# A decoder step on one core: pages laid out channel-major for the compression, convolution sums kept in PSUM, page rests on GpSimd

**Trace summary.** The page is one execution under the profiler, slowest core; times in us unless marked ns, Lnnn a source line. Parts: engine busy times, 40 slices in busy tenths (PEclk is TensorE's granted clock), DMA queues, the critical chain, the costliest instruction groups (busy, mean ns, idle before and its releaser), DMA issues.

```text
span 1706.4 us, 31569 instructions
## 1 busy us (share of the span) xinstructions
PE 1638.6 (96%) x11163; PEld 1515.7 (89%) x11163; DVE 1094.4 (64%) x2050; ACT 695.4 (41%) x1060; POOL 228.4 (13%) x339
## 2 busy tenths in 40 slices
PE   8999999899999969999999999999997988999997
PEld 7999999788788769999999999999765658999997
DVE  6666555688879777666555566655576565766644
ACT  5333343455555554333333333334464443433222
POOL 0000004054445300000000100000242540000000
PEclk9999999799999979999999999999798899999999
DMA  5445456143434543443458444345506983444342
GB/s 187 150 151 194 139 174 219 66 137 115 136 99 136 213 167 138 152 152 128 150 176 232 155 149 148 133 150 182 173 1 214 299 279 124 148 147 147 125 153 99
DMA packets 70999, 266.09 MB, mean 156 GB/s; under 512 B 11611, under 2 KB 32476, under 8 KB 55674
## 3 DMA queue, kind: packets, MB, share of 16 engines
q1 hardware_dynamic: 54378, 203.39, 34.7%
q0 software_dynamic: 16224, 57.48, 10.6%
q10 hardware_dynamic: 320, 4.19, 1.1%
HBM read 261.37 MB, written 12.64 MB: 161 GB/s over the span
## 4 chain that ended last, share of the span: by engine, by line
PE 90%; DVE 3%; issue 2%; ACT 2%; DMA 2%; POOLq 1%; POOL 0%; SPq 0%; DVEq 0%; ACTq 0%
PE PSA L564 25%; PE PSA L565 25%; PE PSA L566 25%; PE PSA L668 3%; PE PSA L948 2%; PE PSA L856 1%; PE PSA L896 1%; DMA G_f<-in_cache_kv 1%; PE PSA L916 1%; PE PSA L865 1%; PE PSA L883 1%; PE PSA L699 1%; PE PSA L698 1%; PE PSA L749 1%; POOLq L352 1%
## 5 line engine op out<-in xcount | busy, mean ns | idle before, releaser
L564 PE MATMUL PSA<-H_f32r,S_f32r 128*128 128x320 f32 (+1 forms) x2080 | 684.8, 329 | 18.5 <-DVE H_f32r L1583 9.6
L566 PE MATMUL PSA<-H_f32r,S_f32r 128*128 128x320 f32 (+1 forms) x2080 | 669.9, 322 | 0.0
L565 PE MATMUL PSA<-H_f32r,S_f32r 128*128 128x320 f32 x1824 | 566.6, 311 | 0.0
L1445 DVE TENSOR_TENSOR S_f32r<-W,S_f32r 128x2048 fp32r<-128x2048 f32 (+1 forms) x177 | 362.8, 2049 | 109.2 <-ACT S_f32r L1081 100.7
L564 PEld LDWEIGHTS PSA<-H_f32r,S_f32r 128*128 128x128 f32 x2080 | 395.2, 190 | 30.0 <-issue 17.5
L1081 ACT ACTIVATE S_f32r<-W 128x2048 fp32r<-128x2048 f32 (+1 forms) x177 | 303.3, 1714 | 254.7 <-PE PSA L566 254.2
L566 PEld LDWEIGHTS PSA<-H_f32r,S_f32r 128*128 128x128 f32 x2080 | 394.9, 190 | 12.0
L565 PEld LDWEIGHTS PSA<-H_f32r,S_f32r 128*128 128x128 f32 x1824 | 345.1, 189 | 0.5
L565 PE MATMUL PSA<-G_f32r,S_f32r 128*128 128x320 f32 (+1 forms) x960 | 321.2, 335 | 0.0
L1114 ACT ACTIVATE tmp<-tmp 128x320 f32<-128x320 f32 x96 | 45.3, 472 | 441.5 <-DVE tmp L1520 441.5
L564 PE MATMUL PSA<-G_f32r,S_f32r 128*128 128x320 f32 x704 | 218.1, 310 | 0.0
(11 more groups left out here) (249 smaller groups left out, 1411.0 us busy)
## 6 DMA issues: line engine op xcount, KB each, us to landing
W<-in_w_up SPq DMA_DIRECT2D x87, 1024.0 KB, 4.8
W<-in_w_down SPq DMA_DIRECT2D x64, 704.0 KB, 4.0
W<-in_w_pw SPq DMA_DIRECT2D x12, 1024.0 KB, 5.1
G_f<-in_cache_kv POOLq DMA_DIRECT2D x96, 128.0 KB, 4.6
G_f<-in_cache_keys SPq DMA_DIRECT2D x64, 128.0 KB, 3.3
W<-in_win_cache SPq DMA_DIRECT2D x16, 512.0 KB, 7.7
S_f<-in_cache_keys SPq DMA_DIRECT2D x64, 128.0 KB, 2.9
out_win_sample<-in_state_kv_win POOLq DMA_DIRECT2D x1, 8064.0 KB, 9.3
```

The lines of the kernel that those rows point to most:

```text
L564: pe.matmul(out, w[0], x[0], start=start, stop=False)
L565: pe.matmul(out, w[0], x[1], start=False, stop=False)
L566: return pe.matmul(out, w[1], x[0], start=False, stop=stop)
L1445: dve.tensor_tensor(lo, raw, hi, ALU.subtract).then_inc(m["lo_ready"], 1)
```

**Starting point.**

- Time, median of 3 runs: 1708.36 us (1706.05 to 1710.19)
- The profiled execution's own time: 1708.13 us
- Its span in the profile: 1706.4 us
- Busy in the span: TensorE matmul (PE): 1638.6 us (96%)
- VectorE (DVE): 1094.4 us (64%)
- ScalarE (ACT): 695.4 us (41%)
- GpSimd (POOL): 228.4 us (13%)
- Mean granted TensorE clock, share of full speed: 0.965

**Computes.**

```python
def conv_module(h, prev, w_pw1, w_dw, b_dw, ln_g, ln_b, w_pw2):
    a, b = jnp.split(h @ w_pw1, 2, axis=-1)
    v = a * jax.nn.sigmoid(b)
    full = jnp.concatenate([prev.astype(v.dtype), v], axis=1)
    c = lax.conv_general_dilated(full, w_dw[:, None, :].astype(full.dtype), (1,), 'VALID',
                                 dimension_numbers=('NWC', 'WIO', 'NWC'),
                                 feature_group_count=D_MODEL) + b_dw
    cf = c.astype(F32)
    mu = jnp.mean(cf, axis=-1, keepdims=True)
    var = jnp.mean(jnp.square(cf - mu), axis=-1, keepdims=True)
    n = ((cf - mu) * lax.rsqrt(var + EPS) * ln_g.astype(F32) + ln_b.astype(F32)).astype(c.dtype)
    return jax.nn.silu(n) @ w_pw2, full[:, full.shape[1] - (CONV_W - 1):]

def compress(rows, w1, b1, w2, b2, pe):
    B, T = rows.shape[:2]
    n16 = T // CMP_STRIDE
    ch = rows[:, :n16 * CMP_STRIDE].reshape(B, n16, CMP_STRIDE, N_KV, HEAD_DIM)
    first = jnp.einsum('bnsgd,sdh->bngh', ch, w1[:CMP_STRIDE])
    second = jnp.einsum('bnsgd,sdh->bngh', ch, w1[CMP_STRIDE:])
    z = first[:, :-1] + second[:, 1:] + (b1 + jnp.einsum('sd,sdh->h', pe, w1))
    return jax.nn.gelu(z) @ w2 + b2
```

**Modification.** The host lays the two compressed branches of each cached page out with channels first, as 2 halves of 128 partitions by 256 numbers (pairs of rows j, branch, and 8 positions by 4 groups), so a page half lands in SBUF with the channels on the partitions. The transposes and the gathering are dropped: the halves are loaded by plain transfers of 128 KB with page numbers from registers, those of sequence 0 from GpSimd's queue, the others from SyncE's. A step is now one tile j with both branches (1024 numbers a partition): ScalarE writes its high part straight from the loaded page into one of four buffers, GpSimd subtracts it from the page for the rest, TensorE does twelve products. VectorE keeps the convolution alone, with its sums in PSUM (five banks), sample and prompt parts in turn. The loops over sequences are unrolled. The first conversions of the compression weights and the first page tiles stand between the last two pw1 slabs, and the first products among the constants of the first layer. The channel mean is asked for after the fifth tile of the last sequence, and the centring, the squares and their sum are done in two wide halves; the scaling goes two channel tiles at a time.

```diff
+        csumP = PSA[:, 4:8, :].rearrange("p b (h t) -> p (b h) t", h=2)
+        csumS = PS[3].rearrange("p (k t) -> p k t", k=KT)
+        cen = area(GF, 0, KT, T)
+        cen_sq = area(GF, KT * T, KT, T)
...
+        STG = [area(GF, 4720 + u * 4096, NPAGE, 4, 2, 32) for u in range(2)]
...
+        RTh = [area(rowsR, u * RTB, 2, RT) for u in range(3)] + [area(HR, D, 2, RT)]
+        RTl = [area(GR, 12912 + u * RTB, 2, RT) for u in range(2)] + [area(HR, D + u * RTB, 2, RT) for u in (1, 2)]
...
+        def load_half(eng, u, g, ns, loaded):
+
+            for k, n in enumerate(ns):
+                eng.dma_start(STG[u][:, 4 * g + k, :, :, :].rearrange("p j c x -> p (j c x)"),
+                              compressed[bass.ds(n, 1), u, :, :].rearrange("a p x -> p (a x)")).then_inc(loaded, 16)
...
+            def cached_halves():
+                sp.wait_ge(m["conv_rows"], 4)
...
+                for b in range(1, NB):
+                    ns = [page_numbers(sp, b, g) for g in range(NGRP)]
+                    for u in range(2):
+                        sp.wait_ge(m["rt_ready"], KT * (b - 1) + 4 * u + 4)
+                        for g in range(NGRP):
+                            load_half(sp, u, g, ns[g], gathered[u])
...
-            pairs = cache.rearrange("n t (h c) g d -> (n t h) (c g d)", h=2)
-            with pool.Fori(0, NB) as b:
-                for u in range(2):
-                    pool.wait_ge(half_used[u], b + 1)
-
-                    pool.tensor_copy(cslot[:, 8 * u:8 * u + 8], cidx[:, bass.ds(b * CS + 8 * u, 8)]) \
-                        .then_inc(m["slot_ready"], 1)
...
-                    for s in range(8):
-                        pool.indirect_dma_start(
-                            out=STG[u][:, s, :], out_offset=None, in_=pairs,
-                            in_offset=bass.IndirectOffsetOnAxis(ap=cslot[:, 8 * u + s:8 * u + s + 1], axis=0)) \
-                            .then_inc(gathered[u], 16)
-
+            for u in range(2):
+                for g in range(NGRP):
+                    load_half(pool, u, g, page_numbers(pool, 0, g), first_gathered[u])
+
+            def cached_low(b, j):
+
+                i = KT * b + j
+                hi, lo = RTh[i % NRT], RTl[i % NRT]
+                pool.wait_ge(m["rt_high"], i + 1)
+                if i == 2:
+                    pool.wait_ge(m["slab_used"], PH["pw1"].end + CREDIT)
+                if i < NRT:
+                    pool.memset(lo[:, :, NKV * P:RT].bitcast(F32), 0.0).then_inc(m["pool_step"], 1)
+                t = pool.tensor_tensor(lo[:, :, 0:NKV * P].rearrange("p c (n x) -> p c n x", x=32),
+                                       STG[j // 4][:, :, j % 4, :, :].rearrange("p n c x -> p c n x"),
+                                       hi[:, :, 0:NKV * P].rearrange("p c (n x) -> p c n x", x=32), ALU.subtract)
+                t.then_inc(m["rt_ready"], 1)
+
+            for b in range(NB):
+                for j in range(KT):
+                    cached_low(b, j)
...
-                def turn(self, b, t):
-                    n, c = self.n, t % 2
-                    pe.wait_ge(m["rt_ready"], b * 16 + (t + 1))
-                    pe.wait_ge(m["rl_ready"], b * 16 + (t + 1))
-                    for g in range(NKV):
-                        tr = pe.transpose(PS[5 + c][:, g * n:g * n + n], RL[0:n, c, g * P:g * P + P], ident[0:n, 0:n])
-                    tr.then_inc(m["rt_turned"], 1)
...
+            def cached_first(b, j, cs=(0, 1)):
+
+                i = KT * b + j
+                pe.wait_ge(m["rt_ready"], i + 1)
+                for c in cs:
+                    if j == 0 and b:
+                        pe.wait_ge(m["gelu_ready"], 2 * (b - 1) + c + 1)
+                    elif j == 0:
+                        pe.wait_ge(m["w1_low"], c + 1)
                     for h in range(2):
-                        mm = self.layer(z, c, 8 * h + j, lambda x: x[:, j % 2, c, h:4 * n + h], t < 2 and h == 0,
-                                        j == 7 and h == 1)
-                    if t >= 14:
+                        mm = product(PS[c], [w[:, c, KT * h + j, :] for w in w1s],
+                                     [x[i % NRT][:, c, NKV * h:NKV * h + NKV * P] for x in (RTh, RTl)],
+                                     j == 0 and h == 0, j == KT - 1 and h == 1)
+                    if c:
+                        mm.then_inc(m["rt_used"], 1)
+                    elif j == KT - 1:
                         mm.then_inc(m["z_ready"], 1)
 
...
+            def cached_second(b):
+                pe.wait_ge(m["gelu_ready"], 2 * b + 2)
+                pe.wait_ge(*((m["kv_out"], 2 * b) if b else (m["cst_ready"], 2)))
+                h4 = hgel[:, 0, :].rearrange("p (q g n) -> p g q n", q=2, g=2)
+                for g in range(2):
+                    mm = pe.matmul(PS[2][g * HD:g * HD + HD, 0:2 * P], w2[:, 0, :], h4[:, g, :, :], start=True, stop=True)
+                mm.then_inc(m["kv_ready"], 1)
...
+            pe.wait_ge(m["misc_loaded"], 16 * 7)
+            pe.wait_ge(m["evac_done"], outs_[0] + CREDIT)
+            cached_first(0, 0, (0,))
+            constants(0)
+            conv_turns()
+            cached_first(0, 1, (0,))
+            constants(1).then_inc(m["cst_summed"], 1)
+            cached_first(0, 0, (1,))
+            cached_first(0, 1, (1,))
+            for b in range(NB):
+                for j in range(0 if b else 2, KT if b < NB - 1 else KT - 2):
+                    cached_first(b, j)
+                    if b and j == 2:
+                        cached_second(b - 1)
+                    if b == NB - 1 and j == 4:
+                        pe.wait_ge(m["kv_out"], 2 * b)
+                        channel_mean((m["ssum_ready"], 1), 2)
             for c in range(2):
...
-            channel_mean((m["ln_step"], KT))
+                for j in (KT - 2, KT - 1):
+                    cached_first(NB - 1, j, (c,))
+            channel_mean((m["ln_step"], 1))
+            pe.wait_ge(m["mean_out"], 1)
+            cached_second(NB - 1)
...
+            def cached_high(b, j):
+
+                i, u = KT * b + j, j // 4
+                hi = RTh[i % NRT]
+                if j % 4 == 0:
+                    act.wait_ge(gathered[u] if b else first_gathered[u], 16 * NPAGE * max(b, 1))
+                if i >= NRT:
+                    act.wait_ge(m["rt_used"], i - NRT + 1)
+                else:
+                    act.activation(hi[:, :, NKV * P:RT], vecs[:, 0:2 * NKV].rearrange("p (c x) -> p c x", c=2), ACT.Copy,
+                                   scale=0.0).then_inc(m["act_step"], 1)
+                a = act.activation(hi[:, :, 0:NKV * P].rearrange("p c (n x) -> p c n x", x=32),
+                                   STG[u][:, :, j % 4, :, :].rearrange("p n c x -> p c n x"), ACT.Copy)
+                a.then_inc(m["rt_high"], 1)
...
+            def first_tiles():
+                for j in range(3):
+                    cached_high(0, j)
+                w1_high(0, PH["pw1"].end - 1 + CREDIT)
+
+            glu("pw1", None, ACT.Sigmoid, first_tiles)
+            w1_high(1, PH["pw1"].end + CREDIT)
...
+            act.activation(stat[:, 1, :], PS[2][:, 0:T], ACT.Copy).then_inc(m["mean_out"], 1)
+            act.wait_ge(m["rt_ready"], KT * (NB - 1) + 4)
+            for h in range(2):
+                seen.wait(act, m["cen_ready"])
+                act.activation(cen_sq[:, 4 * h:4 * h + 4, :], cen[:, 4 * h:4 * h + 4, :], ACT.Square).then_inc(m["sq_ready"], 1)
+            cached_gelu(NB - 1, 0)
             split(PH["pw2"], 0, 0)
-            cached.results(NB - 1)
-            for k in range(KT):
-                seen.wait(act, m["cen_ready"])
-                if k >= 4:
-                    act.wait_ge(m["ln_step"], k - 3)
-                act.activation(tmp[:, k % 4, :], csum[:, k, :], ACT.Square).then_inc(m["sq_ready"], 1)
+            cached_gelu(NB - 1, 1)
...
+            def w1_rest(c):
+                dve.wait_ge(m["w1_high"], c + 1)
+                dve.tensor_tensor(w1s[1][:, c, :, :], w1[:, c, :, :], w1s[0][:, c, :, :], ALU.subtract) \
+                    .then_inc(m["w1_low"], 1)
+            slabs("pw1", None, conv_rows_in, between=lambda: w1_rest(0))
...
-            TAPS_AT_ONCE = 4
-
-            def compression_step(b, t):
-
-                j, c = t // 2, t % 2
-                dve.wait_ge(m["rt_high"], b * 16 + (t + 1))
-                dve.tensor_tensor(RTs[1][:, j % 2, c, 0:4 * P], PS[5 + c][:, 0:4 * P], RTs[0][:, j % 2, c, 0:4 * P],
-                                  ALU.subtract).then_inc(m["rt_ready"], 1)
-
-            def convolution_step(b, t):
-
-                a = t // 4
-                for k in range(2 * (t % 4), 2 * (t % 4) + 2):
-                    o1, i1, o2, i2 = conv_tiles(k)
-                    for h, (o, x) in enumerate(((o1, i1), (o2, i2))):
-                        dve.wait_ge(m["conv_step"], b * (16 * TAPS_AT_ONCE) + (16 * a + 2 * k + h + 1))
```

(152 more changed lines are left out.)

226 lines of the change are left out of this document (67 added, 159 removed).

**After the run.** Faster: a run takes 2.7% less time than it did.

The changed kernel takes 1665.03 us (median of 4 runs, 1663.1 to 1667.5), the kernel before 1709.28 us beside it; the ratio is 0.9729 (95% interval 0.9693 to 0.9766). It is 44 us faster, where 79 us were forecast.

A forecast was written before the change was run, and what follows sets the result against it. TensorE was taken to bound the compression stage; 56 us from transposes, about 7 at the entry, about 9 from channel sum, filling and draining, and 7 at the end sum to 79 us: 1708 - 79 = 1629 us, range 1612 to 1660.

The forecast's parts named there:

- Main cause of the gain: Compression stage: removing 16 groups of four transposes at 0.44 us, 7.0 us a sequence, saves 8 x 7.0 = 56 us.
- TensorE alone bounds the stage: Compression stage: the batch-to-batch chain of waits is TensorE's alone, 33.1 us a sequence, of which 26.1 us stay.
- GpSimd keeps up: Compression stage: GpSimd's 1,024-element difference takes 1.9 to 2.5 us a tile, inside TensorE's 3.3 us.
- the surcharge: VectorE's 248 pairs of convolution sums: 146 us, perhaps 175 with sums in PSUM, out of some 190 available.
- Entry, filling and draining: Compression stage: earlier conversions, page tiles and first products save about 7 us; channel sum and shorter filling and draining about 9.
- The end of the stage: Last product to second pw2 slab: 27.9 us falls to about 21, 7 us less, through earlier squares and wider scaling.

**Why the prediction was right about the pace and wrong about the time.**

The forecast was 1629 us, a gain of 79 us; measured were 1665 us and 44 us. The direction was right, the size not, and the time lies outside the range. The gain comes from the compression stage, where a sequence now takes 27.4 us instead of 34.2; the largest part of what is missing was lost right behind the stage, where an 8 MB copy now holds up a weight load.

**Main cause of the gain: right in its size.** The forecast was that transposes of 7.0 us a sequence would leave TensorE, 56 us in all, and that GpSimd and VectorE would keep up. The trace shows 34.2 us a sequence before and 27.4 us after, so 6.8 us, and 8 x 6.8 = 54 us of the 55.8 us by which the last product ends earlier (599.4 to 543.6 us). That the sizes agree so well is partly luck. Both ends were forecast without the products at half the granted clock that follow a second layer: 33.1 us for a sequence before, where the mean was 34.2, and 26.1 us for one after, where it was 27.4.

**TensorE alone bounds the stage: wrong as a cause.** TensorE was the engine in front, but others stood close behind it. With most transposes left out of the kernel before, which by an estimate takes 37 us from TensorE, the time fell by only 20 us, a sequence took 30.6 us, and TensorE waited for the page rests, the low parts that VectorE works out between its convolution steps. With those rests cut short as well these waits were gone and the sequence took 30.6 us again; the chain of waits then went through GpSimd's gathers of the pages. The change takes away all three at once, the transposes, the rests on VectorE and the gathers, and the pace goes to 27.4 us. No run moved the rests or the gathers alone, so what each is worth by itself is not shown.

**GpSimd keeps up: right.** The estimate for a difference of 1,024 numbers was 1.9 to 2.5 us; it measures 2.38 to 2.50 us, by the buffers it works on, against 3.4 us a tile for TensorE. The Trainium skill, "GPSIMD Engine Reference", section "3.1 Elementwise — side-by-side cycle accounting", gives about 2.6 cycles an element for two inputs and 4497 ns for 2048 elements; half of that, an estimate of 2.25 us by that page, is close to the trace. VectorE's convolution steps with their sums in PSUM took 483 and 283 ns, against 478 and 278 in SBUF. So the surcharge that the forecast allowed them (175 us instead of 146) did not come: the 240 pairs behind the first tap ran from 324.4 to 464.5 us.

**Entry, filling and draining: the 16 us in the sum were not there.** The forecast had 7 us for the work moved ahead of the stage and 9 us for a shorter filling and draining. Transposes and products together ended earlier by 55.8 us, and 54 of these are the pace; up to the first second layer only 4.3 us were gained, less than one sequence's 6.8. Two errors stand behind this. The 33.1 us taken as a sequence of the kernel before was one of its quick ones: the trace has 34.7, 34.7, 33.1, 34.7, 34.7 and 33.2 us. The quick ones lack the 5 or 6 products at half the granted clock behind the second layer (the changed kernel too took 25.8 us for a sequence where its clock did not fall). Eight times 34.2 is the stage's 274 us, and what looked like 9 us of filling and draining was the difference to 33.1. And part of what the entry gained was lost again, since TensorE waits 2.8 us for the pages of sequence 1, to 349 us, and then runs 7 products at half the granted clock (0.67 from 350 to 355 us). SyncE first issues nine stores, reads 16 page numbers and issues 16 loads, 18 us in all. With page numbers and loads put first, the kernel took 1657.9 us, 7.1 us less. In its trace the last product ends 4.9 us earlier, 1.9 us of them ahead of the first second layer and the rest because the clock stayed at full through the next two sequences.

**The end of the stage: the step that failed.** The sum had no term for a transfer of the stage before meeting a load of the stage behind. The forecast was that the way from the last product to the second pw2 slab would shrink from 27.9 to 21 us, since the norm is done beside the last sequence. It grew to 36.6 us, and 5.7 us more were lost behind it. The norm did as was said: with the 8 MB copy of window rows left out, the second slab's products start 18.3 us after the last page product (545.1 to 563.4 us), better than the forecast. But that copy, which GpSimd issues when its last page tile is done, now comes 12.6 us before the load of the second slab instead of 35 us. The load took 27.9 us in place of 5. Without the copy the changed kernel took 1644.3 us, 20.7 us less; the kernel before took the same without it (1709.3 us against 1709.8 us). With the copy kept and issued in eight parts between the sequences the changed kernel took 1647.6 us. In the spans the forecast's 79 us stand against 41.2 us; of the 37.8 us between them 21.6 lie behind the last page product (15.9 up to the second slab, 5.7 after it), 14.6 in entry, filling and draining, and 1.6 in the pace. The collision is the largest part of the missing gain, the entry with filling and draining the second.

**What to carry to other kernels.**

When a stage gets shorter, list the transfers that are issued at its end by an engine that the change has freed or sped up, and ask which load the next stage then wants at the same moment; a large copy from DRAM to DRAM that nobody waits for belongs in parts where the DMA queues have room. Before a stage's bound is taken from one period of the chain, take the mean over all periods, and add up each of the other engines' work per period too: here the limits came at 34.2 us and, with TensorE's and then VectorE's work cut, at 30.6 us both times.

**What the runs showed of the hardware.**

- A load of 1 MB took 27.9 us, and the next one, issued 0.4 us behind it, 34.7 us while an 8 MB copy from DRAM to DRAM was under way, though the 16 DMA engines were far from full. The windows of the changed kernel while the load was out (DMA share and GB/s last):

```profile
565.00:570.00 5.00, 0.00 (x0) 0.00 (x0) 0.00 (x0) 0.00 (x0) 0.00 (x0) 0.50 0.42 181
570.00:575.00 5.00, 0.00 (x0) 0.00 (x0) 0.00 (x0) 0.00 (x0) 0.00 (x0) 0.50 0.48 207
```

  The packets show where the load waited. By queue (packets, MB, share of 16 engines; q0 is GpSimd's with the copy, q1 SyncE's with the two loads), for 549 to 560 us and for 560 to 578 us:

```profile
q0 software_dynamic: 32, 2.06, 44.0%
q1 hardware_dynamic: 168, 1.25, 30.3%
...
q0 software_dynamic: 55, 3.55, 45.5%
q1 hardware_dynamic: 56, 0.39, 5.2%
```

  The copy moved in 128 packets of 64,512 bytes, 2.4 us each, eight at a time from 536.8 to 580.4 us; a packet of the loads has 8 KB and takes 0.3 us. More than half of the loads went through quickly, and what was left came at some eight packets per round of the copy's. That fits a copy on eight of the 16 engines, and the loads' shares on those eight waiting behind its large packets. The Trainium skill, "DMA: Bandwidth & Descriptors", section "Why a DMA increments its semaphore by 16 and not by 1", says that the number of engines for a transfer is the largest, up to 16, that divides its slowest dimension, and the copy has 8 rows there. By that page it would lie on 8 engines, and the trace agrees with its eight packets at a time. No run gives the copy another shape at the same moment.
- One part of the copy, 1 MB, beside each sequence left the pace at 27.4 us a sequence; the page loads of 128 KB took 2.4 us (median) there. Two parts at once beside the first page loads of sequence 1 made these take 6.7 us.
- Behind each second layer (2.9 us of small products, and 0.58 us before them) the changed kernel's TensorE runs 7 or 8 products of 512 columns at 0.43 us instead of 0.24, at half the granted clock, which is the level of 1.2 GHz (0.66 granted on average from 445 to 450 us, 1.00 in the windows of 5 us on both sides). The kernel before had 5 or 6 of these behind four of its first six second layers. That is about 1.5 us a sequence, and the reason why TensorE's 96 products and second layer take 27.4 and not 26.1 us: in the run with the page loads put first, two sequences without such a stretch took 25.8 us each.
- A sum kept in PSUM cost VectorE no more than one in SBUF: 483 ns against 478 for 256 numbers, 283 against 278 for 64. The rows for 256, of the changed kernel and of the kernel before:

```profile
L1650 DVE SCALAR_TENSOR_TENSOR PSA<-G_f,vec_table,PSA 128x256 f32<-128x256 f32 x240 | 115.8, 483 | 0.0
...
L1690 DVE SCALAR_TENSOR_TENSOR H_f<-G_f,vec_table,H_f 128x256 f32<-128x256 f32 x240 | 114.6, 478 | 0.0
```
